# A decoder block on eight cores: other PSUM banks for the key projections and for the repeated rows

**Trace summary.** One profiled execution on the slowest core, in us unless ns is written; L12 is line 12 of the kernel. 1 busy time (PEld: TensorE's weight loads), 2 busy tenths in 40 slices (PEclk: granted clock), 3 DMA queues, 4 the chain that ended last, 5 costly groups with the idle time before them and its releaser, 6 DMA issues.

```text
span 421.4 us, 5104 instructions; the slowest of 8 cores (410.6 to 421.4 us)
## 1 busy us (share of the span) xinstructions
PE 283.9 (67%) x1998; PEld 173.9 (41%) x1998; DVE 208.8 (50%) x480; ACT 64.8 (15%) x108; POOL 172.1 (41%) x149
## 2 busy tenths in 40 slices
PE   5999999799999999998940666105840066500863
PEld 4587555597636885556510423002410032200431
DVE  1798967545210112233899910789327730089103
ACT  3433043312211112012150110001100000000100
POOL 3335131180000000000778764777667665476720
PEclk9599999989999999989965598655995559955698
DMA  6999999959899968995699999999999999999991
GB/s 172 318 333 341 323 340 343 340 201 343 267 335 334 348 248 310 324 339 240 213 310 328 297 308 334 336 324 362 308 338 317 322 309 333 320 302 341 315 341 49
DMA packets 29154, 128.57 MB, mean 305 GB/s; under 512 B 4025, under 2 KB 4669, under 8 KB 22218
## 3 DMA queue, kind: packets, MB, share of 16 engines
q0 software_dynamic: 18592, 67.14, 48.8%
q1 hardware_dynamic: 10240, 60.90, 42.6%
q10 hardware_dynamic: 298, 0.20, 0.1%
HBM read 127.96 MB, written 0.26 MB: 304 GB/s over the span
## 4 chain that ended last, share of the span: by engine, by line
PE 43%; DMA 39%; issue 10%; POOL 5%; DVE 2%; ACT 0%; POOLq 0%; DVEq 0%
DMA ring<-in_u_tab,expert 19%; DMA ring<-in_v_tab,expert 18%; PE proj L184 13%; PE proj L451 9%; PE scores L555 5%; POOL ring L1032 5%; PE proj L478 4%; PE scores L451 3%; PE turn L488 2%; DMA ring<-in_panels 2%; PE scores L503 2%; PE proj L572 2%; PE turn L281 1%; PE scores L465 1%; POOL wk_lo L400 1%
## 5 line engine op out<-in xcount | busy, mean ns | idle before, releaser
L1097 PE MATMUL scores<-ring,diagonal 128*64 128x256 f32 x512 | 78.9, 455 | 119.1 <-DVE diagonal L1227 96.0
L1032 POOL DMA_INDIRECT ring<-in_u_tab,expert x64 | 68.2, 1065 | 143.7 <-DVE expert L1201 107.8
L1216 DVE SCALAR_TENSOR_TENSOR ring<-ring,x_both 128x1024 f32<-128x1024 f32 x64 | 77.1, 1223 | 73.4 <-DMA ring<-in_u_tab,expert 72.7
L1097 PEld LDWEIGHTS scores<-ring,diagonal 128*64 128x64 f32 x512 | 39.5, 161 | 159.6 <-DVE diagonal L1227 79.5
L1032 POOL DMA_INDIRECT ring<-in_v_tab,expert x64 | 70.2, 1096 | 29.6 <-issue 19.5
L400 POOL TENSOR_TENSOR wk_lo<-ring,wk_hi 128x1024 fp32r<-128x1024 f32 x8 | 20.1, 2506 | 39.9 <-ACT wk_hi L632 39.8
L184 PE MATMUL proj<-ring,own 128*64 128x512 f32 x128 | 29.9, 621 | 0.0
L1143 ACT ACTIVATE weight<-dots 128x16 f32<-128x16 f32 x4 | 0.9, 215 | 143.7 <-DVE ring L1216 143.7
L478 PE MATMUL proj<-ring,own 128*64 128x128 f32 x256 | 16.2, 288 | 3.1 <-issue 3.1
L408 POOL TENSOR_TENSOR rows_lo<-ring,rows_hi 128x1024 fp32r<-128x1024 f32 x4 | 10.4, 2632 | 18.4 <-ACT rows_hi L658 18.4
L478 PEld LDWEIGHTS proj<-ring,own 128*64 128x64 f32 x256 | 15.4, 147 | 4.2 <-issue 4.2
(11 more groups left out here) (224 smaller groups left out, 401.0 us busy)
## 6 DMA issues: line engine op xcount, KB each, us to landing
ring<-in_panels SPq DMA_DIRECT2D x53, 1024.0 KB, 17.4
ring<-in_panels SPq DMA_DIRECT2D x6, 512.0 KB, 10.3
sub_keys<-in_sub_keys_columns SPq DMA_DIRECT2D x1, 1024.0 KB, 5.7
ring<-in_u_tab,expert POOLq DMA_INDIRECT x64, 11.6
ring<-in_v_tab,expert POOLq DMA_INDIRECT x64, 11.0
own<-in_own_columns SPq DMA_DIRECT2D x1, 256.0 KB, 16.3
mask<-in_mask SPq DMA_DIRECT2D x1, 256.0 KB, 26.2
x<-in_own_rows SPq DMA_DIRECT2D x1, 256.0 KB, 17.4
```

What stands on the lines that cost most here:

```text
L1032: self.nc.gpsimd.indirect_dma_start(self.shared.ring.rows[:, self.slot(n)], None, self.a[("u_tab", "v_tab")[table]][0], bass.IndirectOffse ...
L1097: last = nc.tensor.matmul(self.sums[part][OWN * half:OWN * half + OWN], self.diagonal[:, fold % 2, k], rows[:, first:first + HALF // 2], s ...
L1216: v_.scalar_tensor_tensor(rows, rows, 1.0, self.x1_both[:], ALU.mult, ALU.mult, accum_out=self.dots[:, fold, k:k + 1]).then_inc(self.dotte ...
```

**Timings so far.**

- median of 3 runs: 422.53 us (422.43 to 427.56)
- profiled execution: 423.26 us
- its slowest core (4): span from first to last instruction: 421.4 us
- spans of the other cores: 410.6 to 420.6 us
- TensorE busy: 283.9 us, 67% of the span
- VectorE busy: 208.8 us, 50%
- GpSimd busy: 172.1 us, 41%
- ScalarE busy: 64.8 us, 15%
- DMA: 128.57 MB, mean 305 GB/s

**Task.**

```
p = x @ W_in                       # columns: h, b, c, q, k, v (1024 each), gates (2048)
A: y_conv = b * conv3_causal(c * h)
B: y_attn = rmsnorm(softmax(q1 k1) v - lam * softmax(q2 k2) v)    # 8 heads, 2 components of 64
   q, k: rotary on 16 of 64 dims, angle = position * inv_freq
   lam = exp(sum(lq1*lk1)) - exp(sum(lq2*lk2)) + 0.2
m = sig(gA) * (y_conv @ P_A) + sig(gB) * (y_attn @ P_B)
x = LayerNorm(alpha * x + m @ W_o)
x = LayerNorm(alpha * x + PEER(x)) # per token 8 heads x 16 experts, rows gathered from u_tab and v_tab
```

**Modification.** Keys 0, 1, 6 and 7 are projected into score banks too: `key_bank` gives bank `head % 6` for all but keys 4 and 5, so keys 6 and 7 lie in banks 0 and 1. The repeated positions go to turning bank 1 (that of "probs0"), the lambda vectors to turning bank 0 (that of "q"). `BLOCKS` loses k0, k1, k6 and k7: "q" now comes first, then k4, k5, b, h, c; all later blocks keep their bank. The waits follow: keys 6 and 7 wait for two signals of `scores_read` (both maxima of pair 0); the scores of pairs 2 and 3 both wait for all eight keys; the turn of the queries waits for `lam_ready`, which `score` no longer does.

```diff
-BLOCKS = ["k0", "k1", "q", "k4", "k5", "b", "k6", "k7", "h", "c", "conv_gate", "attn_gate", "o",
+BLOCKS = ["q", "k4", "k5", "b", "h", "c", "conv_gate", "attn_gate", "o",
...
-        return self.shared.scores[:, head] if head in (2, 3) else self.shared.proj[f"k{head}"]
+        return self.shared.proj[f"k{head}"] if head in (4, 5) else self.shared.scores[:, head % 6]
...
-            nc.tensor.matmul(scores[:, 1], self.ones[:], self.position_row, start=True, stop=True).then_inc(self.rows_spread, 1)
+            nc.tensor.matmul(turn["probs0"], self.ones[:], self.position_row, start=True, stop=True).then_inc(self.rows_spread, 1)
             pe.wait_ge(self.lam_loaded, 64)
-            nc.tensor.matmul(scores[:, 0, 0:4 * HD], self.ones[:], self.lam_row, start=True, stop=True) \
+            nc.tensor.matmul(turn["q"][:, 0:4 * HD], self.ones[:], self.lam_row, start=True, stop=True) \
                 .then_inc(self.rows_spread, 1)
...
         def turn_queries():
             pe.wait_ge(self.q_ready, 1)
+            pe.wait_ge(self.lam_ready, 1)
...
-            if head not in (2, 3):
+            if head in (4, 5):
                 proj.wait_free(pe, name)
+            elif head >= 6:
+                pe.wait_ge(self.scores_read, 2)
...
         def score(pair):
             shared.turn.wait_read(pe, "q")
-            pe.wait_ge(self.lam_ready, 1)
-            pe.wait_ge(self.k_ready, 2 * pair + 2)
+            pe.wait_ge(self.k_ready, 8 if pair >= 2 else 2 * pair + 2)
...
-            if head in (2, 3):
+            if head in (4, 5):
+                rotated.then_inc(proj.reading(name), 1)
+            else:
                 rotated.then_inc(self.early_read, 1)
...
-                dve.wait_ge(self.early_read, head - 1)
...
+                dve.wait_ge(self.early_read, head + 1 if head < 4 else head - 1)
```

More of the change, by code:

```diff
@@ L766, in vector @@
         dve.wait_ge(self.rows_spread, 1)
-        step(v_.tensor_scalar(angle[:, 0:T], shared.scores[:, 1], self.freq[:, 0:1], None, ALU.mult))
+        step(v_.tensor_scalar(angle[:, 0:T], turn["probs0"], self.freq[:, 0:1], None, ALU.mult))
         step(v_.tensor_copy(self.own_position[:, 1:2], self.own_position[:, 0:1].bitcast(I32)))
@@ L782, in rotate_key @@
             rotated = v_.tensor_tensor(self.kT[:, slot], bank, trig[:, 0, 0:T], ALU.mult)
-            if head in (2, 3):
+            if head in (4, 5):
+                rotated.then_inc(proj.reading(name), 1)
+            else:
                 rotated.then_inc(self.early_read, 1)
-            else:
-                rotated.then_inc(proj.reading(name), 1)
-            step(v_.tensor_tensor(self.k_partner[:], self.k_partner[:], trig[:, 1, 0:T], ALU.mult))
-            if head in (2, 3):
-                dve.wait_ge(self.early_read, head - 1)
-            else:
-                proj.wait_read(dve, name)
+            step(v_.tensor_tensor(self.k_partner[:], self.k_partner[:], trig[:, 1, 0:T], ALU.mult))
+            if head in (4, 5):
+                proj.wait_read(dve, name)
+            else:
+                dve.wait_ge(self.early_read, head + 1 if head < 4 else head - 1)
             v_.tensor_tensor(self.kT[:, slot], self.kT[:, slot], self.k_partner[:], ALU.add).then_inc(self.k_ready, 1)
@@ L840, in vector @@
         dve.wait_ge(self.rows_spread, 2)
-        step(v_.tensor_copy(part[:, 0:4 * HD], shared.scores[:, 0, 0:4 * HD]))
+        step(v_.tensor_copy(part[:, 0:4 * HD], turn["q"][:, 0:4 * HD]))
         product = part[:, 4 * HD:5 * HD]
```

**Effect.** Change in run time: -0.88%.

The changed kernel takes 417.61 us (median of 19 runs, 415.56 to 421.41), the kernel before, timed beside it, 422.43 us (19 runs). The ratio is 0.9912, with a 95% interval of 0.9891 to 0.9932: 3.7 us less, 2.9 to 4.6. The medians alone are 4.8 us apart. (Executions in which the cores of one die ran slow are left out of every ratio here, but not of the medians.) Forecast were 418.1 us and 4.4 us less. Within 2% it counts as no change; by its interval it is faster. The profiled execution took 417.97 us, its slowest core, 4 again, has a span of 416.2 us.

What follows compares the result with a forecast made beforehand. TensorE was taken to bound the kernel from about 17 to 195 us, DMA the gathers from about 200 us. The stall's 3.07 and the low clock's 1.35 sum to 4.4 us: 422.53 − 4.4 = 418.1 us, range 415.8 to 421.0.

Steps and rivals of the forecast that it cites:

- the second term: At conv_part(0) on core 4: the low clock behind the stall goes, giving back 1.35 us.
- (a): Before conv_part(0): with keys 6 and 7 out of the projection banks, TensorE's stall goes, giving back 3.07 us.
- (b): At conv_part(0) on core 4: without the idle stretch the low clock goes, 1.35 us back, bounds 0 to 1.35.
- the low clock only moves: Rival: the slowest core gets a new low-clock stretch elsewhere and keeps only the stall's gain; 419.5 us, chance 0.26.
- (c): At key 6: keys 6 and 7 wait for both maxima of pair 0; margin 2.3 us, cost nothing.
- (d): At score(2): pair 2's score waits for all eight keys instead of six; margin 3.6 us, cost nothing.
- The second rival: At score(2): key 7's last addition waits out GpSimd's four subtractions, 1.7 us late; 419.8 us, chance 0.05.
- (e): Query block: core 7's 1.59 us wait goes, 0.6 stays at the queries' turn; cores 0, 2, 6 less; core 4: 0.
- (f): Positions and lambdas to turning banks, keys 0 and 1 to score banks: cost nothing, bounds −0.2 to +0.2 us.
- the same 220.5 us: Expert gathers on core 4: from first gather to end of span they take as long as before, 220.5 us.
- one of the prediction's own signs of being wrong: Gathers: the prediction is wrong if their stretch on the slowest core is longer by more than 3 us.
- that rival: Gathers: cores sharing one memory come nearer together and are served slower, core 4 up to 6.7 us longer; chance 0.05.

Runs made afterwards that it cites:

- bias_apart: Changed kernel with the second bias block moved from before the conv gate to before the attention gate; ratio to the kernel before 0.9874.
- the front part alone: Changed kernel with keys 6 and 7 back in projection banks, positions, lambdas, keys 0 and 1 and the query block as changed; ratio to the kernel before 0.9995.
- busy_later: Changed kernel with 10 extra matmuls of 256 columns ahead of conv_part(0), so TensorE comes later but busy; ratio to the kernel before 0.9994.
- stall_back: Changed kernel with one added wait for key 7's product with the cosines before conv_part(0); ratio to the kernel before 1.0012.
- gates_dense: Changed kernel with the second bias block before the attention gate and pair 3's turn behind the conv gate; ratio to the kernel before 0.9879, 421.99 us.
- gates_dense_3_dummies: gates_dense with 3 instead of 5 dummy matmuls at the first LayerNorm; ratio to the kernel before 0.9893, 421.93 us.
- changed_third: The changed kernel as it is, timed again on chip C; ratio to the kernel before 0.9899, 422.65 us.
- changed_again: The changed kernel as it is, timed again on chip B, three executions; ratio to the kernel before 0.9847.
- filled_stall: Kernel before with 6 overwritten matmuls of 256 columns ahead of conv_part(0), filling the stall; ratio to the kernel before 1.0034.

**Why the prediction was right, and where not.**

The direction and the first term of the sum, the stall, were right; the second term was not confirmed. That the time of 418.1 us fits is therefore partly luck: 3.1 us lies inside the measured 2.9 to 4.6 as well as 4.4 does, so the time can't speak for the second term.

(a) *The stall.* Right and shown three ways: 3.07 us forecast, 3.14 us measured on every core (15.15 to 12.01, the 0.1 us from release to start included). Keys 6 and 7 alone carry the gain (0.9902, 0.9914); one wait added to the changed kernel ends it (1.0012). Nothing is late next at `conv_part(0)`.

(b) *The low clock, 1.35 us.* Not confirmed. It did leave `conv_part(0)`, as said, but with the stall filled by busy work, which takes the low clock away there and leaves the 15.15 us, the time did not fall (1.0034, 1.0003 to 1.0066). What I had as a rival at 0.26, that the low clock only moves, fits the pair of profiles on the first chip better: 11 low stretches before, 12 after. It is not the whole story either: in the table there are 11 to 19 where TensorE stands idle for 3 us, 6 to 12 where it doesn't (`bias_apart`, which changes the gates, left aside). I took a term of core 4's profile for one of the slowest core in the median, and which core that is, and where its clock is low, changes from run to run. Of the 3.7 us on the first chip 0.6 lie beyond the stall, less than the interval can tell; the 6.5 us and 4.3 us of chips B and C (1.53% and 1.01% of 425) point to more, the former from three executions. How much of that is the clock stays open.

(c), (d) *New waits.* Right, both free: key 6 follows block "b" without a hole, 7.0 us after its start on all cores, before and after, and `score(2)` has 3.5 us or more to spare. The second rival, an addition locked out until GpSimd is through, did not happen.

(e) *Query block.* Right in kind: cores 3 and 7 give back 0.9 us between the query block and the turn of the queries (17.1 us instead of 16.2), and the front part alone shows no gain (0.9995). Wrong in the cores: 0, 2 and 6 have no hole there, and core 3, whose query block had waited 0.27 us before, was not named. (f) No price shows, but (f) was not tried apart from (e).

*The gathers.* On the mean over the cores right: what TensorE gains arrives (busy_later), and the gathers did not grow (220.8 to 219.2 us). On core 4, for which the sum was made, wrong: "the same 220.5 us" became 223.8, 3.3 us more, and its first gather came 8.5 us earlier, not 3 to 5. By the letter that is one of the prediction's own signs of being wrong (over 3 us more on the slowest core). As the gathers of the single cores took 217.0 to 223.7 us before and 217.1 to 223.8 after, I take it for their spread and not for a price of the change; the sign was set too close to that spread. That core 4 stays slowest is true of this profile, by 1.5 us over core 1, but it says little. That all eight cores draw on one memory and slow one another, as that rival had it, no run shows.

**What to carry to other kernels.**

Look for a hole of equal length on every core: here it came from the program and paid back in full, and the read that ended 0.1 us before it ended was its cause although the profile named none. A wait put back by itself, as in `stall_back`, turns that reading into proof. A double buffer in PSUM stalls when the reader of block i − 2 has its work queued behind something slow; giving that block a bank idle at the time costs only a wait that is already over. Don't credit a low-clock stretch on one core to the median of the slowest one, unless an experiment that removes it, and brings none elsewhere, gains.

**What the runs showed of the hardware.**

The granted clock fell without any idle of size. In the changed kernel's conv gate it is 0.50 on four cores, behind 0.2 us of recorded idle and 1.9 us of matmuls that use 4 rows of the array; stretches of core 4 (length, TensorE busy, clock, DMA share, GB/s):

```profile
104.00:106.00 2.00, 2.00 (x10) 0.95 1.13 422
106.00:108.00 2.00, 2.00 (x6) 0.50 0.96 279
108.00:110.00 2.00, 2.00 (x8) 0.70 0.97 299
```

With the 4-row matmuls split in two it was low at the gates on 1 core of 8 (behind a piece of 1.1 us), and in gates_dense and gates_dense_3_dummies on none. The same kind of 4-row matmuls, 1.9 us in one piece, stands ahead of the LayerNorm's dummies. That these rows are the cause is not shown apart from the order around them.

On chip C TensorE was slower in dense stretches, with no idle in them. The rows give length, TensorE busy, clock, DMA share, GB/s: core 3 of changed_third, and under it core 3 of changed_again.

```profile
20.00:40.00 20.00, 20.00 (x81) 0.88 1.00 341
40.00:60.00 20.00, 20.00 (x86) 0.90 0.97 334
...
46.00:48.00 2.00, 2.00 (x8) 0.81 0.95 336
52.00:54.00 2.00, 2.00 (x11) 1.00 0.96 343
```

```profile
20.00:40.00 20.00, 20.00 (x91) 1.00 1.00 331
40.00:60.00 20.00, 20.00 (x92) 1.00 0.98 333
```

The query block took 8.63 us on core 3 of changed_third (7.09 on core 3 of changed_again). In stretches of 2 us the clock is seen to be at 0.81 for some 10 us and then at 1.00 again. The Trainium skill (TensorE: Matmul & The Clock Gate, "Seeing it yourself") tells of a limit on peak current that lowers the clock of a whole die to 13/16 once three of its cores run dense matmuls. The 0.81 of chip C agrees with that figure. The rest agrees only in part: in gates_dense cores 6 and 7 have 0.86 from 40 to 60 us while cores 4 and 5 of the same die stay at 1.00, and the rows of chip B, as dense, stay at 1.00.

Holes without a releaser stand inside `conv_part(3)`, after 17 of its 64 records in the kernel before and after 19 in the changed one, 0.1 to 2.0 us, on some cores and not on others; some cores have one in `conv_part(1)` too. Panels are not their cause, since all four have been used before that point. They keep a fixed place in the order of instructions: in filled_stall, with 12 records put in ahead, the hole in `conv_part(3)` comes after 5 records instead of 17. What it is that stops TensorE there, no run shows.
